# VectorE's order between two groups of a recurrent mixer: one inverse step earlier, the read-out sum ahead of the other

**Profile.** The page is one execution under the profiler, slowest core; times in us unless marked ns, Lnnn a source line. Parts: engine busy times, 40 slices in busy tenths (PEclk is TensorE's granted clock), DMA queues, the critical chain, the costliest instruction groups (busy, mean ns, idle before and its releaser), DMA issues. The chain is left out here.

```text
span 3038.0 us, 78524 instructions; the slowest of 8 cores (3015.3 to 3038.0 us)
## 1 busy us (share of the span) xinstructions
PE 2443.7 (80%) x36134; PEld 2023.5 (67%) x36134; DVE 1339.5 (44%) x2449; ACT 588.7 (19%) x1044; POOL 334.4 (11%) x353
## 2 busy tenths in 40 slices
PE   5228999999856888788788786599969749999997
PEld 2128999999855767677687686599969744444443
DVE  6651777877423335344254352310011384444443
ACT  0031112112324323334233331000000110000001
POOL 0000000000002112111221120000000012223221
PEclk9669999999977888788788876699989879999998
DMA  9613666666541001011010000468858529999995
GB/s 309 215 45 120 228 239 241 243 248 250 172 159 38 28 19 44 4 43 31 16 44 28 20 7 5 144 238 283 293 172 295 189 95 330 333 334 336 331 334 195
DMA packets 105832, 508.95 MB, mean 168 GB/s; under 512 B 21280, under 2 KB 30752, under 8 KB 57632
## 3 DMA queue, kind: packets, MB, share of 16 engines
q1 hardware_dynamic: 74976, 317.67, 31.3%
q0 software_dynamic: 23040, 167.78, 16.4%
q10 hardware_dynamic: 7488, 18.48, 1.6%
HBM read 482.39 MB, written 21.50 MB: 166 GB/s over the span
## 5 line engine op out<-in xcount | busy, mean ns | idle before, releaser
L130 PE MATMUL kvr_ps<-h_hi,kvr_w_hi 128*128 128x320 f32 (+1 forms) x1280 | 311.4, 308 | 37.1 <-DVE kvr_w_lo L119 36.5
L2042 DVE CUSTOM_DVE_ANT_0 e_prod<-e_u,e_h_ps 128x1024 f32<-128x1024 f32 x160 | 195.3, 1221 | 288.3 <-DMA e_u<-in_u_tab,e_ids 274.0
L130 PE MATMUL kvr_ps<-h_lo,kvr_w_hi 128*128 128x320 f32 (+1 forms) x1280 | 307.7, 305 | 0.0
L130 PE MATMUL kvr_ps<-h_hi,kvr_w_lo 128*128 128x320 f32 (+1 forms) x1280 | 307.6, 305 | 0.0
L142 DVE CUSTOM_DVE_ANT_0 kvr_prod<-kvr_ada,cond_rows 128x2048 f32<-128x2048 f32 x128 | 292.8, 2288 | 2.2
L1973 PE MATMUL e_o_ps<-e_v,e_act 128*80 128x512 f32 x640 | 287.8, 593 | 0.5 <-DVE e_act L2033 0.5
L130 PEld LDWEIGHTS kvr_ps<-h_hi,kvr_w_hi 128*128 128x128 f32 x1280 | 223.6, 192 | 45.5 <-issue 26.0
L130 PEld LDWEIGHTS kvr_ps<-h_lo,kvr_w_hi 128*128 128x128 f32 x1280 | 224.6, 192 | 0.0
L130 PEld LDWEIGHTS kvr_ps<-h_hi,kvr_w_lo 128*128 128x128 f32 x1280 | 224.6, 192 | 0.0
L119 DVE TENSOR_TENSOR kvr_w_lo<-kvr_w_raw,kvr_w_hi 128x1024 fp32r<-128x1024 f32 x96 | 117.4, 1223 | 196.6 <-ACT kvr_w_hi L115 196.6
L1973 PEld LDWEIGHTS e_o_ps<-e_v,e_act 128*80 128x80 f32 x640 | 95.7, 150 | 146.4 <-issue 136.5
(11 more groups left out here) (329 smaller groups left out, 4186.8 us busy)
## 6 DMA issues: line engine op xcount, KB each, us to landing
own_w<-in_w_own SPq DMA_DIRECT2D x114, 1024.0 KB, 5.7
kvr_ada<-in_w_ada_rows SPq DMA_DIRECT2D x64, 1024.0 KB, 6.6
kvr_w_raw<-in_w_kvr SPq DMA_DIRECT2D x96, 512.0 KB, 7.2
m_rows<-in_w_ada_rows SPq DMA_DIRECT2D x20, 1024.0 KB, 19.3
s_kv<-kvr_out ACTq DMA_DIRECT2D x32, 416.0 KB, 2.5
r_kv<-s_kv SPq DMA_DIRECT2D x32, 416.0 KB, 4.4
m_ada<-in_w_ada_early SPq DMA_DIRECT2D x12, 1024.0 KB, 21.6
x_in<-in_x SPq DMA_DIRECT2D x16, 320.0 KB, 8.5
```

Source lines behind the costliest of these rows:

```text
L130: last = pe.matmul(out[:, bank, 0:t1 - t0], w, x[:, slot * UK + k, t0:t1], start=(slot == 0 and k == 0 and n == 0), stop=(slot == 1 and k ...
L2042: dve.tensor_tensor_reduce(prod[:], u[:, t % SLOTS, half * HALF_D:(half + 1) * HALF_D], h_ps[:, half, :], 1.0, 0.0, ALU.mult, ALU.add, sco ...
```

**Timings so far.**

- median of 3 runs: 3021.35 us
- the profiled execution, its own time: 3039.72 us
- its span, slowest core: 3038.0 us
- TensorE matmul busy: 2443.7 us (80%)
- VectorE busy: 1339.5 us (44%)
- ScalarE, GpSimd busy: 588.7 us (19%), 334.4 us (11%)
- granted TensorE clock, mean of the cores: 0.874 to 0.880

**Reference program.**

```python
def step(S, inp):
    r_t, w_t, k_t, v_t, a_t, b_t = inp
    sa = jnp.einsum('bhvk,bhk->bhv', S, a_t)
    S = S * w_t[:, :, None, :] + sa[..., None] * b_t[:, :, None, :] + v_t[..., None] * k_t[:, :, None, :]
    return S, jnp.einsum('bhvk,bhk->bhv', S, r_t)
...
S_fin, out = lax.scan(step, S0, xs, reverse=reverse)
```

**Patch.** VectorE's first inverse step, until now done for both batches behind the seventh stack, is called for one batch at a time. The first batch's stands behind the products of the fifth stack, in front of the chain's sixth step; the second batch's stands behind the read-out sum. A wait for the former group's solve goes with it. The computation and all other engines' programs are as before.

```diff
-        def first_inverse_dve(dve, i):
-            for b, stacks in enumerate(BATCHES):
...
-                if b == 0 and i:
-                    dve.wait_ge(g_out, NS * i)
...
+        def first_inverse_dve(dve, i, b):
+            stacks = BATCHES[b]
+            n, at = len(stacks), batch_stacks(b)
+            shape = (P, n, UNITS, 32)
+            dve.wait_ge(m_in, NS * i + stacks[-1] + 1)
+            dve.tensor_tensor(xt[:, at], m[:, at, :, 0:32], masks[:, 0, None, None, :].to_broadcast(shape), ALU.mult
+                              ).then_inc(xt_part, 1)
+            dve.wait_ge(xt_part, 2 * i + b + 1)
+            dve.tensor_tensor(xt[:, at], xt[:, at], eye32[:, None, None, :].to_broadcast(shape), ALU.add).then_inc(xt_ready, 1)
+            dve.wait_ge(xt_ready, 10 * i + b + 1)
+            dve.transpose(x[:, at], xt[:, at]).then_inc(x_ready, 1)
...
-            first_inverse_dve(dve, 0)
+            for b in range(2):
+                first_inverse_dve(dve, 0, b)
...
                     if more:
                         products_dve(dve, i + 1, s)
+                        if s == 4:
+                            first_inverse_dve(dve, i + 1, 0)
+                outputs_dve(dve, i)
                 if more:
-                    first_inverse_dve(dve, i + 1)
-                outputs_dve(dve, i)
+                    first_inverse_dve(dve, i + 1, 1)
```

More of the change, by code:

```diff
@@ L990, in bonus_dve @@
             last.then_inc(bonus_in, 1)
-        def first_inverse_dve(dve, i):
-            for b, stacks in enumerate(BATCHES):
-                n, at = len(stacks), batch_stacks(b)
-                shape = (P, n, UNITS, 32)
-                dve.wait_ge(m_in, NS * i + stacks[-1] + 1)
-                if b == 0 and i:
-                    dve.wait_ge(g_out, NS * i)
[L999 to L1004, removed]
+        def first_inverse_dve(dve, i, b):
[9 more added lines that the diff above has]
+            dve.transpose(x[:, at], xt[:, at]).then_inc(x_ready, 1)
         def inverse_dve(dve, i, prep):
```

**Forecast.** TensorE was taken to set the pace, except while idle for VectorE's sum; wait and clock gains of 8 to 10 us in each of 7 passages, 55 to 65 us in all, gave 2962 us, 8 times in 10 between 2940 and 2999.

**Effect.** Faster: a run takes 1.5% less time than it did.

The changed kernel takes 2977.09 us (median of 4 runs, 2974.74 to 2980.76) against 3020.34 us of the kernel before, measured beside it: a ratio of 0.9854, with a 95% interval of 0.9835 to 0.9873, or 43.3 us less. The span of the profiled execution fell from 3038.0 to 2977.1 us, TensorE's busy time from 2443.7 to 2422.9 us. The profiled execution of before, 3039.72 us, was itself 19 us above the median, so the two spans aren't subtracted here. The slowest core was core 3 before and is core 1 now, and the rows of after are from core 1.

The account below looks back on a forecast made before the run.

Parts of the forecast that it names:

- TensorE waits for VectorE's sum, and the wait disappears: Passage between groups: TensorE idles 4.50 us until the read-out sum; 2 to 3.5 us of it are left as gain.
- The wait also cost clock: Behind TensorE's idle stretch the granted clock is 0.50, returning to 1.00 only in the window that begins at 1345.
- selection and bonus at full clock: Behind the read-out sum: if the clock stays at 1.00, these 7.63 us at half clock take about 3.8 us less.
- The chain's delay: First batch's step, 3.58 us at most, in front of chain step six delays the last two stacks 1 to 2.5 us.
- The way to a slower kernel: TensorE waits 3.58 us at chain step six, clock falls, 7 passages lose some 3 us each: 3042 us; slower 0.02.
- The start of the inverse at full clock: Behind selection and bonus: if the clock stays at 1.00, the inverse's half-speed start takes another 2 to 3 us less.
- the clock staying at 1.00: Clock holds through selection, bonus and inverse start: 8 to 10 us in each of 7 passages, 55 to 65 us in all.
- falling all the same: The clock drops in the passages even with the order changed: only some 14 to 25 us come in all.

**Why the prediction was right in its direction and 15 us too low.**

The main cause of the measured 43.3 us: in the passage between two groups VectorE did 6.35 us of work that nobody needed yet in front of a sum that TensorE was waiting for. With that sum alone put in front of this work, and the first batch's step left behind the seventh stack, the kernel took 0.9846 of the time of before; the whole change took 0.9854. The early place of the first batch's step adds nothing to that beyond the intervals, 0.002 to either side.

- **TensorE waits for VectorE's sum, and the wait disappears: right.** TensorE idled 4.50 us in front of the selection; with the change it goes from the solve products into the selection without idle time, and the sum is ready 1.7 us early.
- **The wait also cost clock: right, but it ended sooner than forecast.** The selection ran at a granted clock of 0.50, so 1.2 of 2.4 GHz, behind the idle time, and runs at 1.00 now. With the idle time filled by unread matmuls in the kernel before, it ran at 1.00 too, and the kernel took 0.9935 of its time although no wait was removed. Of the 6.96 us that the stretch up to the selected tokens lost, 2.6 us are TensorE's own work there, 7.66 us busy on the mean before and 5.08 us now, and the rest, 4.4 us, is the wait. The forecast had 3.8 us for selection and bonus at full clock; they went from 7.63 to 4.36 us, 3.3 us less. In the one of the seven passages in which the clock stayed at 1.00 through both they still took 4.18 us, so they do not quite halve.
- **The chain's delay: mis-sized, on the safe side.** Forecast were 1 to 2.5 us, from a first step of 3.58 us; the step takes 2.07 us in its new place, where GpSimd is idle, and the chain stretch grew by 0.69 us (0.43 us on the mean of 8 cores). The way to a slower kernel, TensorE waiting there for the whole 3.58 us, did not come: it waits 0.99 us. So 3.7 us of the wait were left as gain, where 2 to 3.5 were forecast, and that made up for a small part of the next step's error.
- **The start of the inverse at full clock, another 2 to 3 us: wrong, and this is the step that failed.** The forecast took the idle time for the only reason of the lower clock. With the idle time gone the clock fell all the same, in the bonus products, with TensorE busy without a gap since the solve products; the inverse's first products took 2.34 us as before, and the preparation's first matmuls 6.26 us instead of 5.21. From the selected tokens to the crossing block, a stretch that takes in the end of the bonus products and the inverse, 60.55 us passed instead of 60.98 on the mean of 8 cores: 0.4 us less, where 2 to 3 us were forecast for the start of the inverse alone. (The Trainium skill, "TensorE: Matmul & The Clock Gate", "What's actually happening", has the gate follow how busy TensorE was of late. For the idle time the trace agrees: 1.00 ahead of it, 0.50 behind it. For the fall in the bonus products the busy share of the windows, 2.00 of 2.00 us, does not show it.)
- **Even a full clock at the start of the inverse brings little.** With wide unread matmuls between those of the selection, the clock was 1.00 from the selection to the inverse's first product in all passages. The stretch from the selected tokens to the crossing block took 59.80 us, 0.75 us less than with the change alone, though the clock was at 0.50 for 6.1 us less of it.

So 8 to 10 us were forecast per passage and 5.8 came on the slowest cores, 6.9 on the mean of 8: the wait, and the clock for one short stretch. The two cases that the forecast set apart, the clock staying at 1.00 (55 to 65 us) and falling all the same (14 to 25 us), both came in part, since it stayed through the selection and fell behind it; 43.3 us lie between. Why the inverse takes nearly the same time wherever in it the clock is low was not tried; it stays open.

**What to carry to other kernels.**

In a passage where engines hand work to one another, list for each instruction of the in-order engine who waits for it, and put the one that ends another engine's idle time first; it need not be paired with any other move. Count the clock behind an idle stretch as part of its price, but only up to the next stretch of work that loses the clock by itself: look at the granted clock there in every passage before adding it to the gain. Read a VectorE duration together with GpSimd's timeline: the same mask took 1.23 us beside GpSimd's products and 0.68 us away from them, though when it started together with one of them it took 0.68 us, and GpSimd's became longer. And before reading a difference of 1 us in one stretch, compare all cores: here they differ by as much within one run.

**What the runs showed that was not expected.**

- The granted clock fell from 1.00 to 0.50 with TensorE's matmuls busy for 2.00 of 2.00 us and 1.50 of 1.50 us in the windows before. What ran there were selecting matmuls of 64 and 16 columns and bonus products of 2 columns; with matmuls of 128 columns between them it stayed at 1.00 into the inverse.
- The first batch's mask took 1.15 to 1.23 us in the kernel before, beside GpSimd's multiplications, and 0.68 us without them. Where it took 1.23 us it started 0.49 us into one of these, at 1321.48 us, and ended 0.55 us behind the end of it. With the sum alone put first it started 0.05 us behind the start of one (1306.27 and 1306.22 us): then the mask took 0.68 us, and the GpSimd multiplication 1.58 us instead of 0.99. In these rows one of the two waits for the other; no run was made to test that.
- With the first batch alone put early, TensorE waited the same 1.63 us in front of the selection in all seven passages of core 5. In six the clock fell 0.1 to 2.3 us behind the selection's start; in the other it kept 1.00 until the bonus products.
